# K and V as tiles in halves, four orders of work, and the second feed-forward's norm on GpSimd

**Profile.** The page is one execution under the profiler, slowest core; times in us unless marked ns, Lnnn a source line. Parts: engine busy times, 40 slices in busy tenths (PEclk is TensorE's granted clock), DMA queues, the critical chain, the costliest instruction groups (busy, mean ns, idle before and its releaser), DMA issues.

```text
span 1386.4 us, 28612 instructions
## 1 busy us (share of the span) xinstructions
PE 1326.0 (96%) x11286; PEld 1253.6 (90%) x11286; DVE 828.8 (60%) x1392; ACT 550.5 (40%) x810; POOL 380.4 (27%) x501
## 2 busy tenths in 40 slices
PE   6999999999999998997999999999989999999996
PEld 5999999999997897884999888779989999999996
DVE  4355545565555346994998533236888648855864
ACT  4433222212234252124877634224644324522444
POOL 4124434367981501122557632200000000000000
PEclk8999999999999999998999999999999999999998
DMA  9758778877333473235222498973345436533431
GB/s 133 209 182 254 254 230 265 259 232 255 103 109 94 72 119 94 74 103 81 77 62 62 120 310 279 327 246 109 93 159 182 120 99 186 171 107 122 130 92 65
DMA packets 244673, 216.26 MB, mean 156 GB/s; under 512 B 32001, under 2 KB 203145, under 8 KB 244570
## 3 DMA queue, kind: packets, MB, share of 16 engines
q1 hardware_dynamic: 202272, 138.38, 34.1%
q0 software_dynamic: 21808, 66.12, 16.0%
q10 hardware_dynamic: 20490, 10.36, 3.5%
HBM read 182.22 MB, written 31.41 MB: 154 GB/s over the span
## 4 chain that ended last, share of the span: by engine, by line
PE 90%; DVE 3%; ACT 2%; DMA 1%; issue 1%; SPq 1%; ACTq 0%; POOL 0%; POOLq 0%; DVEq 0%
PE ps L836 32%; PE ps L930 16%; PE ps L980 10%; PE ps L814 6%; PE ps L1295 4%; PE ps L1418 4%; PE ps L1311 4%; PE ps L1120 3%; PE ps L1378 2%; PE ps L1492 1%; PE ps L1390 1%; PE ps L1072 1%; PE ps L1449 1%; PE ps L1326 1%; PE ps L1335 1%
## 5 line engine op out<-in xcount | busy, mean ns | idle before, releaser
L2226 DVE TENSOR_TENSOR w_low<-wraw,w_high 128x1024 fp32r<-128x1024 f32 (+1 forms) x121 | 150.2, 1243 | 142.2 <-ACT w_high L1556 126.4
L1556 ACT ACTIVATE w_high<-wraw 128x1024 fp32r<-128x1024 f32 x75 | 79.4, 1060 | 242.8 <-PE ps L836 239.4
L836 PE MATMUL ps<-hn_high,w_high 128*128 128x272 f32 x704 | 146.7, 290 | 2.9 <-DVE w_low L2226 2.9
L836 PE MATMUL ps<-hn_high,w_low 128*128 128x272 f32 x704 | 146.5, 290 | 0.0
L836 PE MATMUL ps<-hn_low,w_high 128*128 128x272 f32 x704 | 146.0, 289 | 0.0
L836 PEld LDWEIGHTS ps<-hn_high,w_high 128*128 128x128 f32 x704 | 111.7, 190 | 3.0 <-issue 3.0
L836 PEld LDWEIGHTS ps<-hn_low,w_high 128*128 128x128 f32 x704 | 111.6, 190 | 0.0
L836 PEld LDWEIGHTS ps<-hn_high,w_low 128*128 128x128 f32 x704 | 110.7, 190 | 0.0
L836 PE MATMUL ps<-act_high,w_high 128*128 128x272 f32 x464 | 96.6, 289 | 2.6 <-DVE act_low L2226 1.3
L836 PE MATMUL ps<-act_high,w_low 128*128 128x272 f32 x464 | 96.0, 288 | 0.0
L836 PE MATMUL ps<-act_low,w_high 128*128 128x272 f32 x464 | 95.8, 288 | 0.0
(11 more groups left out here) (451 smaller groups left out, 3140.2 us busy)
## 6 DMA issues: line engine op xcount, KB each, us to landing
wraw<-in_w_ffn_in SPq DMA_DIRECT2D x44, 512.0 KB, 5.5
wraw<-in_w_ffn_out SPq DMA_DIRECT2D x32, 512.0 KB, 4.4
sums_even<-in_w_ffn_in POOLq DMA_DIRECT2D x44, 256.0 KB, 4.3
scr_w<-sums_even POOLq DMA_DIRECT2D x44, 256.0 KB, 4.0
wfront<-scr_w SPq DMA_DIRECT2D x44, 256.0 KB, 3.4
wraw<-scr_w SPq DMA_DIRECT2D x44, 256.0 KB, 3.6
wfront<-in_w_ffn_in SPq DMA_DIRECT2D x33, 256.0 KB, 3.2
wraw<-in_w_ffn_in SPq DMA_DIRECT2D x33, 256.0 KB, 3.3
```

The source lines that it names most:

```text
L836: ins = pe.matmul(ps[:, bank + h, 0:HALF], a[:, k, :], x[:, lo_at(k) if x is x_lo else k, h * HALF:(h + 1) * HALF], start=(k == 0 and a is ...
L1556: act_e.activation(wh[:, j % 2, :, :], wraw[:, j, :, :], ACT.Copy).then_inc(s["hi_done"], 1)
L2226: return dve.tensor_tensor(o, a, b, op)
```

**Timings so far.**

| what | value |
|---|---|
| time, median of 3 runs | 1390.2 us (1388.04 to 1395.67) |
| time of the profiled execution | 1388.08 us |
| span of the profiled execution | 1386.4 us |
| busy: TensorE, VectorE, ScalarE, GpSimd | 96%, 60%, 40%, 27% |
| chain that ended last | TensorE 90%, VectorE 3%, ScalarE 2% |
| chain, full fp32 products of the projections (line 814) | 6% |
| 537 to 604 us: TensorE, VectorE, ScalarE busy | 63.07, 62.94, 9.81 us of 67.00 |
| 604 to 652 us: TensorE, VectorE, ScalarE busy | 37.73, 27.02, 19.19 us of 48.00 |
| the scan on VectorE | 536.8 to 578.4 us |
| VectorE, rest of a weight tile of 128x1024 | 1243 ns (mean of 121) |

**Computes.**

```python
h = x + 0.5 * swiglu(rms_norm(x, g_ffn1), w_ffn1_in, w_ffn1_out)
hn = rms_norm(h, g_mix)
u, q, k, v, qi, ki, wi, gs, ga = split(hn @ w_in)
s5  = s5_branch(u)                 # complex diagonal scan, GELU, GLU
att = attention(q, k, v, top_k(indexer(qi, ki, wi))) @ w_att_proj
h = h + (sigmoid(gs) * s5 + sigmoid(ga) * att) @ w_out
h = h + 0.5 * swiglu(rms_norm(h, g_ffn2), w_ffn2_in, w_ffn2_out)
y = rms_norm(h, g_final)           # rms_norm(x, g) = x * (mean(x*x) + eps) ** -0.5 * g
# k, v, ki and the scan's states are outputs too
```

**Modification.** K and V become eight tiles in halves, as u and q are; their rows are then turned to tokens by transposes. VectorE makes the rests of these weight tiles between the steps of the scan, and GpSimd the rest of the normed activations before the tiles. Four orders change: the last q tile is loaded ahead of four of the loads of u and the index pages are loaded between the tiles; the selection rounds of the first block move between the index sums and four of the last block behind the page copies; the two bias products go ahead of the sum of the first norm; the scan is reported done before its final states are made. For the second feed-forward GpSimd adds the squares, ScalarE takes the mean plus epsilon, and GpSimd takes it to the power -1/2.

```diff
-        LAYERS = [..., ("kv", 4, 1), ...]
+        LAYERS = [..., ("kv", 8, 1), ...]
-        UQ = 8
+        UQ, KV = 16, 8
-        ACT_PAGES, POOL_PAGES = 6, 20
+        ACT_PAGES, POOL_PAGES, SP_EARLY = 2, 20, 12
 # SyncE
+            load_tile("q", 3, C_Q)
             for k in range(NS):
                 sp.dma_start(uch[64 + 16 * k:80 + 16 * k, :, NC:UC], ...).then_inc(s["u_in"], 16)
-            load_tile("q", 3, C_Q)
-            load("kv", (0, rows("w_in"), C_K, 256))
+            for i in range(KV):
+                load_tile("kv", i, C_K)
...
+                if i >= 2:
+                    for k in range(2):
+                        kidx_page(sp, 2 * (i - 2) + k)
 # TensorE
             ffn1()
-            norm_sum(1)
             pe.wait_ge(s["par_in"], 16 * PARAMS)
             for k in range(2):
                 ins = pe.matmul(ps[0:HEADS, 6 + k, 0:320], relb, ohp[0:NBKT, 320 * k:320 * k + 320], start=True, stop=True)
+            norm_sum(1)
...
+                low_first = tl < UQ - KV
+                terms = [(slot_high[slot], h_high), (slot_low[slot], h_high), (slot_high[slot], u_low if low_first else hn_low)]
+                for p, (w, x) in enumerate(terms if low_first else (terms[0], terms[2], terms[1])):
...
+            def turn_rows(i):
+                b = 4 * ((first_tile["kv"] + i) % 2) + 2
+                src = kT[:, i, :] if i < 4 else values_t[:, i % 2, :]
+                pe.wait_ge(s["evac"], EV0 + first_tile["kv"] + i + 1)
+                if i >= 2:
+                    pe.wait_ge(s["rows_out"], i - 1)
                 for tt in range(4):
+                    pe.transpose(ps[:, b, P * tt:P * tt + P], src[:, P * tt:P * tt + P], ident[:])
+                pe.transpose(ps[0:32, b + 1, 0:P], src[:, SEQ:NT], ident[:]).then_inc(s["rows_turned"], 1)
+            for i in range(KV):
+                linear_tile(UQ - KV + i)
+                if i:
+                    turn_rows(i - 1)
...
             for q4 in range(4):
+                if q4 == 1:
+                    pe.wait_ge(s["rows_out"], KV)
                 outputs(q4)
+                if q4 == 0:
+                    turn_rows(KV - 1)
 # ScalarE
+            def mean_square(k, b):
+                act_e.wait_ge(s["ssum_done"], k)
+                act_e.activation(rstd[:].rearrange("p (h n) -> p h n", h=2), ps[:, b:b + 2, 0:HALF], ACT.Identity, bias=epsc[:, 0:1],
+                                 scale=1.0 / D).then_inc(s["sqrt_done"], 1)
-                                root(2, 6)
+                                mean_square(2, 6)
...
+            weights_high(UQ - KV + 1)
+            for i in range(KV):
+                n = first_tile["kv"] + i
                 for k in range(ACT_PAGES):
+                    kidx_page(act_e, NB * NPAGE - ACT_PAGES * (KV - i) + k)
                 act_e.wait_ge(s["mm_done"], MM0 + n + 1)
+                if i >= 4 + 2:
+                    act_e.wait_ge(s["rows_turned"], i - 1)
+                dst = kT[:, i, :] if i < 4 else values_t[:, i % 2, :]
+                act_e.activation(two(dst), pair(n % 2, 0), ACT.Copy).then_inc(s["evac"], 1)
+                if i:
+                    rows_out(i - 1)
+                if i + 2 < KV:
+                    weights_high(UQ - KV + i + 2)
+            rows_out(KV - 1)
 # GpSimd
+            for i in range(HN_SPLIT):
+                rhs_low(hn_low[:, 2 * i:2 * i + 2, :], hn[:, 2 * i:2 * i + 2, :], h_high[:, 2 * i:2 * i + 2, :])
...
+            for j in range(1, DK):
+                pool.wait_ge(s["sq_done"], DK + j + 1)
+                if j > 1:
+                    pool.wait_ge(s["sum_done"], DK - 1 + j - 1)
+                pool.tensor_tensor(running[2][:], square_of(2, 0) if j == 1 else running[2][:], square_of(2, j), ALU.add).then_inc(s["sum_done"], 1)
+            pool.wait_ge(s["sqrt_done"], 2)
+            pool.tensor_tensor(rstd[:], rstd[:], minus_half.broadcast_to([P, NT]), ALU.pow).then_inc(s["root_inverse"], 1)
 # VectorE
-                            root_inverse(2)
+                            dve.wait_ge(s["root_inverse"], 1)
+            ROUNDS_BEHIND_PAGES = (0, 0, 2, 2)
+            EARLY_ROUNDS = {7: 2, 11: 3, 15: 3, 19: 2, 23: 6}
...
+                for k in range(EARLY_ROUNDS.get(x, 0)):
+                    top_round(sc[1])
...
+            weights_low(UQ - KV)
             dve.wait_ge(s["chunk_inputs_out"], 4)
             for j in range(1, 8):
                 advance(...)
+                if j in (2, 5, 7):
+                    weights_low(UQ - KV + {2: 1, 5: 2, 7: 3}[j])
...
+            dve.sem_inc(s["scan_done"], 1)
...
-                    if i:
-                        add_square(2, i - 1)
```

More of the change, by code:

```diff
@@ L293, in build @@
         rootwarm = tiny[:, 57:58]
+        minus_half = tiny[:, 63:64]
         def v(k):
@@ L347, in build @@
         ga_lows = (ga_low[:, 0, :, :], ga_low[:, 1, :, :], ga_low2[:, :, :])
+        values_t = idxm[:, 0:2 * NT].rearrange("p (b n) -> p b n", b=2)
         v_rows = vtok.rearrange("p a n -> p (a n)")
@@ L400, in build @@
             "dve_step", "pool_step", "topk_step",
-            "pool_const", "early_pe", "early_act", "shift_mm", "shift_ev", "s5_scalars", "trig_done",
+            "pool_const", "early_pe", "early_act", "root_inverse", "shift_ev", "s5_scalars", "trig_done",
             "prep_done", "input_mats_turned", "input_mats_out", "lag_kernels", "lag_kernels_out",
@@ L406, in build @@
             "chunk_inputs", "chunk_inputs_out", "scan_done", "chunk_outputs", "chunk_outputs_out", "y_turn",
-            "y_turned", "gelu_done", "fin_mm", "fin_ev", "val_gated", "pool_gated",
-            "index_keys_turned", "index_keys_out", "keys_turned", "keys_out", "logits_ready", "relu_done",
+            "y_turned", "gelu_done", "fin_ev", "val_gated", "pool_gated",
+            "index_keys_turned", "index_keys_out", "rows_turned", "rows_out", "logits_ready", "relu_done",
             "index_added", "prompt_selected",
@@ L418, in build @@
             "kv_used", "k_turned", "k_out_act", "k_out_dve", "k_scored", "sample_scores", "sample_biased",
-            "sample_exp", "sample_probs_turned", "sample_probs_out", "sample_values", "sample_values_out",
+            "sample_exp", "second_step_in", "sample_probs_turned", "sample_probs_out", "sample_values", "sample_values_out",
             "sample_att_turned", "sample_att_out",
@@ L430, in build @@
         kv_in = [[sem(f"kv_in{i}_{q}") for i in range(4)] for q in ("first", "last")]
-        LAYERS = [("idx", 1, 1), ("u", 4, 1), ("q", 4, 1), ("kv", 4, 1), ("gs", 8, 1), ("glu", 8, 2)]
+        LAYERS = [("idx", 1, 1), ("u", 4, 1), ("q", 4, 1), ("kv", 8, 1), ("gs", 8, 1), ("glu", 8, 2)]
         first_tile, slot_base, n_, sl_ = {}, {}, 0, [0, 0]
@@ L612, in build @@
         ALLT = n_
-        ACT_PAGES, POOL_PAGES = 6, 20
-        SP_PAGES = NB * NPAGE - 4 * ACT_PAGES - POOL_PAGES
+        ACT_PAGES, POOL_PAGES, SP_EARLY = 2, 20, 12
+        SP_PAGES = NB * NPAGE - KV * ACT_PAGES - POOL_PAGES
         def kidx_page(eng, i, landed="kidx_in"):
@@ L619, in kidx_page, with page_load @@
             eng.dma_start(one(kidx, i), t["cache_kidx"][0][bass.ds(pg, 1), :, :].rearrange("a p d -> p (a d)")).then_inc(s[landed], 16)
-        def page_load(eng, first, src, g, c, i, r):
+        def page_load(eng, first, src, g, c, i, r, landed=None):
+            landed = landed or kv_in[first // 2][r]
             eng.wait_ge(s["kv_used"], i * 4 + (16 * c + 8 * g + r + 1))
@@ L625, in page_load, with page_landed @@
                 pg = eng.value_load(pt_sb[0:1, bass.ds(i * 4 + (32 * g + 8 * k + r), 1)], min_val=0, max_val=src.shape[0] - 1)
-                eng.dma_start(kpage[r][k], src[bass.ds(pg, 1), :, :].rearrange("a p d -> p (a d)")).then_inc(kv_in[first // 2][r], 16)
+                eng.dma_start(kpage[r][k], src[bass.ds(pg, 1), :, :].rearrange("a p d -> p (a d)")).then_inc(landed, 16)
+        def page_landed(half, r, count):
+            if (half, r) != (1, 1):
+                return kv_in[half][r], 32 * count
+            return (kv_in[half][r], 32 * (count - 1)) if count > 1 else (s["second_step_in"], 32)
         def page_loads(eng, first):
@@ L637, in page_loads @@
                             eng.wait_ge(s["tbm_done"], 24 + 4 * r)
-                            page_load(eng, first, src, g, c, 0, r)
+                            if first == 0 or r == 2:
+                                page_load(eng, first, src, g, c, 0, r)
+                            if first == 0 and r == 1:
+                                page_load(eng, 2, src, g, c, 0, r, landed=s["second_step_in"])
                         eng.wait_ge(s["mm_done"], MM0 + ALLT)
@@ L704, in _ @@
                 sp.dma_start(uch[16 * k:16 * k + 16, :, 0:NC], scr_u[k].rearrange("q (g c) n -> c (q g) n", c=GC)).then_inc(s["u_in"], 16)
+            load_tile("q", 3, C_Q)
             for k in range(NS):
```

(119 more changed lines are left out.)

**Estimate beforehand.** The prediction took TensorE to set the pace where the change acts. Its terms, 12.2 + 2.5 + 0.5 + 1 - 2 = 14.2 us, took 1390.2 to 1376 us, between 1366 and 1387.

**Effect.** Run time went up by 4.0%.

The changed kernel takes 1450.2 us (median of 4 runs, 1445.22 to 1452.71) against 1392.9 us for the kernel before: ratio 1.0405, 95% interval 1.035 to 1.046. It is slower by some 57 us.

The account below looks back on a forecast made before the run.

Parts of the forecast that it names:

- The norm on GpSimd, counted as a gain of 1 us: Before the second feed-forward, GpSimd's power replaces the reciprocal: hidden up to about 3.5 us, costing 8 us at 15 us.
- The strongest way to a loss: At the second feed-forward the power takes some 25 us, late splits halve K and V's gain: about 1397 us; slower 0.08.
- The sums of squares: For the second feed-forward's norm, GpSimd's sums cost 1.35 us each, hidden behind the output tiles.
- K and V, counted as 12.2 us less 2 us for stalls: At the K and V stage, eight tiles in halves with transposes take 54.9 instead of 67.1 us; 2 us charged for stalls.
- The last q tile's weights, counted as 2.5 us: At the last query tile, loading weights ahead of four loads of u gains 2.5 us of a 2.85 us wait.
- Other work ahead of the first norm's sum, counted as 0.5 us: Ahead of the first norm's sum, other work placed there gives a gain of 0.5 us.

**Why the prediction was wrong.**

The forecast was 1376 us, a gain of 14 us, between 1366 and 1387; measured were 1450 us. The term that failed is the main cause of the loss: the power -1/2 on GpSimd over 128 x 544 elements. It took 87.7 us, and TensorE stood still for 83.4 us where it had waited 3.7 us for VectorE's reciprocal of 3.56 us. With the reciprocal put back and everything else of the change kept, the kernel took 1367.7 us, a ratio to the kernel before of 0.9833 (0.9798 to 0.9867).

**The norm on GpSimd, counted as a gain of 1 us.** The forecast held that the power is hidden (runs while TensorE still has other products) up to about 3.5 us, which gains the old wait of 3.7 us, and that at 15 us, ten times an addition, it loses 8 us; it booked a gain of 1 us as the middle. The step that failed was to take 15 us for the slow end of an operation that no row priced. The gain of 1 us is not the middle either: halfway between a gain of 3.7 us and a loss of 8 us lies a loss of 2 us. The place was read well: the product that was put in the power's place left TensorE a wait of 1.3 us, so there was a gain of 2.5 us to be had, and 4.3 us of the power were hidden where the forecast said about 3.5. From 4.3 us hidden and the 3.7 us of the old wait, an estimate is that a power of up to 8 us would not have been slower than the reciprocal. The price was wrong by a factor of six against the assumed slow end: 159.7 ns per column, against 2.6 ns per column for an addition (1409 ns over 544), 62 times as much. The strongest way to a loss that the forecast named, 25 us for the power and 1397 us in all (its terms add up to some 1399), had the right mechanism and less than a third of its size. The sums of squares were priced well, at 1.35 us from a product of two tiles and at 1.41 us in the trace. With a term that no row bounded, the chance of slower should not have been 0.08.

The Trainium skill, "GPSIMD Engine Reference", section "Elementwise — side-by-side cycle accounting", has an addition of two fp32 tensors 1.96 times as long on GpSimd as on VectorE. The trace agrees for additions: 1.41 us against the 0.72 us of VectorE's sum of the same shape on the chain of before. That ratio is one of additions, and the power is not near it.

**K and V, counted as 12.2 us less 2 us for stalls.** Right in mechanism, and too small by some 4 us. From the first product of K to the scan's first output product the stage took 67.1 us before and 53.1 us after (537.75 to 590.85), 14.0 us less, and 13.9 us less with the reciprocal put back. The stalls hardly came: TensorE was busy for 52.6 of the 54.0 us from 537 to 591, and waited 0.4 us for the rest of a weight tile. The chain of waits passes through VectorE's scan, with the rests of the weight tiles between its steps, from 537.9 to 581.2 us, and only then through the last tile and a third on TensorE. VectorE and TensorE are about equally full there (50.9 and 52.6 of 54.0 us), as they were before (62.9 and 63.1 of 67.0 us).

**The last q tile's weights, counted as 2.5 us.** Wrong, and small. Issued 6 us earlier, the load took 9.7 us to land instead of 4.06 us, while loads of u were under way, and TensorE still waited 2.74 us for it (2.85 before; 1.91 with the reciprocal put back, a gain of 0.9 us). That the loads shared the DMA engines' time is the likely reason; no run took it apart. In the changed kernel's profiled execution the tile's 48 products then took 7.79 us instead of 6.26 us, at a granted clock of 0.89 against 1.00 in the stretch from 521 to 537 us.

**Other work ahead of the first norm's sum, counted as 0.5 us.** It gained 3.1 us: the index projection, which comes next, starts at 442.15 instead of 445.25. With the reciprocal put back this stayed (the second u tile starts at 476.27 instead of 479.41). In the changed kernel's profiled execution most of it was lost again before that tile (479.04). Its products of 40 columns took 10.55 us instead of 8.88 us, at a granted clock of 0.70 (456 to 467 us) against 0.85 (459 to 468 us), and the wait before the tile was 1.82 instead of 0.72 us, with a u tile's weights and VectorE's split of them on the chain.

**What was not forecast.** TensorE had waited once for a page of the K cache, 4.9 us, as this line of the waits of the kernel before has it:

```profile
PE ps L1378 <- DMA biasmem<-in_cache_k: 4.9, 1, 4.9
```

The change splits the first page loads otherwise between the SyncE and GpSimd queues. The wait is there with 5.3 us in the kernel before with the power alone, and in none of the kernels with the other orders; that the split is the reason is not shown, as no run put it back alone. With the reciprocal put back, the lead at the second feed-forward's sum over the partitions adds up so: 3.1 us ahead of the first norm's sum, 0.9 us at the last q tile, 13.9 us at K and V and 5.8 us behind them, where that wait is gone; 23.8 us with rounding. So the change without the power is worth 25 us, where the forecast's terms without the norm come to 13.2 us. Which order gave which part was only read from the traces.

**What to carry to other kernels.**

Before an elementwise operation is handed to GpSimd, price that operation on GpSimd itself: the time of an addition of the same shape says nothing of a power (1.4 against 87.7 us here). A term that no row of a profile bounds belongs in the range and in the chances with all that it can do, not in the sum with a middle value. When a change of several parts loses, put back the one part that the longest new wait names; here that alone turned a ratio of 1.04 into 0.983.

**What the runs showed of the hardware.**

GpSimd's power on fp32 costs 159.7 ns per column of 128 partitions, measured at 272 and 544 columns with the exponent -1/2 broadcast from one column, where its addition costs about 2.6 ns and its product with the same broadcast about 3.0 ns (1622 ns over 544). Other exponents were not measured.

The long wait cost TensorE little beyond itself. The granted clock was 0.51 while it stood still and 0.78 in the ten microseconds after, against 1.00 in full work; that is the lower level of 1.2 GHz and then the return to 2.4 GHz. A group of four products took 1.11 us at first and 0.67 us from 1088.8 us on. The Trainium skill, "TensorE: Matmul & The Clock Gate", section "What's actually happening", has an idle TensorE at 1.2 GHz, and the trace agrees with its 0.51. The wait of 3.73 us in the kernel with the reciprocal put back was followed by such groups too (1.11 us at 998.4), so little of this came on top: 0.4 us of the difference of the spans is left for it.

The granted clock can also fall while TensorE is busy, and not by the same amount in each execution. In the full fp32 products of 40 columns behind the first norm, with TensorE busy all the time, it was 0.85 in the kernel before, 0.70 in the changed kernel and 0.79 with the reciprocal put back, and these products took 8.88, 10.55 and 9.26 us.
